# A hybrid attention block on eight cores: keys of two heads copied to SBUF, and the order of gate pieces, score steps and turned copies changed

### What is the reference?

```python
h = rmsnorm(x, g_mix)
q_a, k_a, v_a, lr_a, gate_a, q_b, k_b, v_b, gate_b, m_a, m_b = split(h @ w_in)
log_a = log_sigmoid(lr_a @ w_alpha + b_alpha) / 16
# branch A: 4 heads, chunks of 64, decays exp(cumsum(log_a)), past and same-chunk future
o_a = rmsnorm(gla(q_a, k_a, v_a, log_a)) * silu(gate_a)
# branch B: 8 heads, weight w_ts = sigmoid(z_ts) * prod_{s<j<t} (1 - sigmoid(z_tj)), s < t
o_b = stick_breaking(q_b, k_b, v_b) * silu(gate_b)
x = x + (sigmoid(m_a) * (o_a @ w_out_gla) + sigmoid(m_b) * (o_b @ w_out_sb)) @ w_out
x = x + sigmoid(rmsnorm(x) @ w_pg) * (p @ w_pe)
return rmsnorm(x)
```

### What was edited?

It keeps the computation and moves these: keys of heads 2 and 3 go to PSUM in halves and are copied to SBUF by ScalarE (`keep_keys`); GLA scores take the areas A and B by turns; logits 1 to 3, score steps, gate pieces and weight turns get other places in TensorE's order; ScalarE's and VectorE's orders follow; the first key piece is split in two parts; GLA weighing of slice 0 goes ahead of `w0`.

```diff
-    EARLY_GATE = 3
-    GATE_AFTER = {1: [3], 3: [4], 5: [5], 7: [6, 7]}
-    stream_rows("ga", "w_in", GA, range(EARLY_GATE))
-    for h in range(SH):
-        stream_rows("wkt", "wk_t", 0, [h])
-        stream_rows("ga", "w_in", GA, GATE_AFTER.get(h, []))
+    GATE_AHEAD = 6
+    stream_rows("ga", "w_in", GA, range(GATE_AHEAD))
+    stream_rows("wkt", "wk_t", 0, range(SH))
+    stream_rows("ga", "w_in", GA, range(GATE_AHEAD, KD))
...
-            result(("scores", h), "A", 2)
+            result(("scores", h), "AB"[h % 2], 2)
...
# TensorE
                     if k == 0:
+                        pe.wait_ge(key_low, 1)
+                    if k == 1:
                         is_split(piece_of["ka", 0])
...
             for k in range(KD):
-                if k == KD // 2:
-                    gate_logits(1)
                 mm = multiply("qa", k, hTo, [at("qa")[:, 0:QKW]], QKW)
             fills(mm, "qa")
+            gate_logits(1)
...
-                    if half == 1 and k >= 1:
-                        score_steps(0, 2 * (k - 1), 2 * k)
-            score_steps(0, 2 * (KD - 1), SCORE_STEPS)
...
                     key_step(3, half, k)
-                    if (half, k) == (0, 0):
+                    if (half, k) == (1, 0):
                         gate_logits(3)
-                    n = KD * half + k - 4
+                    n = KD * half + k - 1
                     if n >= 0:
-                        score_steps(1, 2 * n, 2 * n + 2)
+                        score_steps(0, n, n + 1)
...
                 half_piece("qb", i, hTo)
-                if i < 3:
-                    score_steps(2, 5 * i, 5 * i + 5)
-                if i >= 4:
-                    score_steps(3, 4 * (i - 4), 4 * (i - 4) + 4)
+                if i < 5:
+                    score_steps(1, 3 * i, 3 * i + 3)
+                else:
+                    score_steps(2, 3 * (i - 5), 3 * (i - 5) + 3)
...
             transpose_half("qbT", 0, qnb)
-            for i in range(EARLY_GATE):
+            for i in range(GATE_AHEAD):
                 first_gate_piece(i)
-            is_taken(pe, ("qb", 1))
-            transpose_half("qbT", 1, qnb)
+                if i < 2:
+                    score_steps(2, 3 * i + 9, 3 * i + 12)
+                else:
+                    score_steps(3, 4 * (i - 2), 4 * (i - 2) + 4)
+                if i == 2:
+                    is_taken(pe, ("qb", 1))
+                    transpose_half("qbT", 1, qnb)
             for h in range(SH):
                 for k in range(KD):
                     key_query(h, k)
-                for i in GATE_AFTER.get(h, []):
-                    first_gate_piece(i)
+            for i in range(GATE_AHEAD, KD):
+                first_gate_piece(i)
...
+            TURN_IN = {3: 0, 4: 1, 6: 2}
             for i, g in enumerate(GROUPS):
                 if i == NB - 2:
                     gate_pieces(GATES[0:1])
-                sb_scores(g, i - 3 if i >= 3 else None)
-            gate_pieces(GATES[1:2])
-            turn_weights(NB - 3)
+                sb_scores(g, TURN_IN.get(i))
+            turn_weights(3)
+            gate_pieces(GATES[1:3])
+            turn_weights(4)
...
             weigh_sb(0, "w1", 1)
-            turn_weights(NB - 2)
-            gate_pieces(GATES[2:3])
-            turn_weights(NB - 1)
+            turn_weights(5)
             gate_pieces(GATES[3:4])
+            turn_weights(6)
+            turn_weights(7)
+            pe.wait_ge(at_low, NB)
+            weigh_gla(0)
             is_taken(pe, ("w", 1, 0))
             is_taken(pe, ("w", 0, 0))
             weigh_sb(0, "w0", 0)
-            pe.wait_ge(at_low, NB)
-            weigh_gla(0)
...
# ScalarE
+            def keep_keys(h, half):
+                is_full(act, ("k", h, half))
+                frees(copy(kept[h - KEYS_KEPT][:, half * BANK:(half + 1) * BANK], at(("k", h, half))[:, :]),
+                      ("k", h, half))
...
+            keep_keys(3, 1)
+            is_full(act, ("scores", 0))
+            decays(2)
...
             take_queries(0)
             high_parts("qb", KD - 1)
+            is_full(act, ("scores", 1))
+            decays(3)
...
# VectorE, the stick-breaking chain
+            for i in range(4):
+                norm_scores(i)
+                if i:
+                    low_pieces("gb", i - 1)
+                if i == 2:
+                    low_slice(0)
+                if i == 3:
+                    low_weights(0)
+                sum_logs(i)
+            norm_scores(4)
+            low_weights(1)
+            zero_behind(6)
+            low_pieces("gb", 3)
+            norm_scores(5)
+            sum_logs(4)
+            sum_logs(5)
...
```

More of the change, by code:

```diff
@@ L123, in weight_plan @@
     stream_halves("pg", "w_ple_gate")
-    return pieces, piece_of, HALF_ORDER, ends_of, GATES, gates_of, EARLY_GATE, GATE_AFTER, LATE_1, LATE_2
+    return pieces, piece_of, HALF_ORDER, ends_of, GATES, gates_of, GATE_AHEAD, LATE_1, LATE_2
 def by_partition(w):
@@ L170, in hybrid_block @@
     Q_SCALE = float(P) ** -0.5
-    pieces, piece_of, HALF_ORDER, ends_of, GATES, gates_of, EARLY_GATE, GATE_AFTER, LATE_1, \
+    pieces, piece_of, HALF_ORDER, ends_of, GATES, gates_of, GATE_AHEAD, LATE_1, \
         LATE_2 = weight_plan(D, QKW, RANK, GH, DV, PK)
@@ L182, in hybrid_block @@
                ("ple", 1): ("pe", 1)}
-    KEYS_IN_TURNS = 2
-    last_of.update({("ka", h): ("k", h) if h != KEYS_IN_TURNS else ("k", h, 1) for h in range(GH)})
+    KEYS_KEPT = 2
+    last_of.update({("ka", h): ("k", h) if h < KEYS_KEPT else ("k", h, 1) for h in range(GH)})
     last_of.update({("wkt", h): ("qp", h) for h in range(SH)})
@@ L282, in hybrid_block @@
     qna = place("qna", [P, QKW], R1 + 62)
-    qnb = place("qnb", [P, D], R1 + 24)
+    qnb = place("qnb", [P, D], R1 + 52)
+    kept = [place(f"kept{i}", [P, T], R1 + at_) for i, at_ in enumerate((52, 24))]
     AT = place("AT", [P, NB * (NB * GW + GW)], R2)
@@ L374, in hybrid_block @@
         turn("qa")
-        turn(("k", KEYS_IN_TURNS, 0))
+        turn(("k", KEYS_KEPT, 0))
         turn("qaT")
-        result(("k", KEYS_IN_TURNS, 1), "T1")
+        result(("k", KEYS_KEPT, 1), "T1")
+        turn(("k", KEYS_KEPT + 1, 0))
+        turn(("k", KEYS_KEPT + 1, 1))
         for h in range(GH):
@@ L386, in hybrid_block @@
         for h in range(SH):
-            result(("qp", h), "BA"[h % 2], 1, 2)
+            result(("qp", h), "AB"[h % 2], 1, 2)
         for i, g in enumerate(GROUPS):
             result(("z", g), "AB"[i % 2])
[L390 to L395, removed]
+        for g in GROUPS:
+            if g == 2:
+                turn(("w1", 0))
+            for r in range(len(w_rounds(g))):
+                turn(("w", g, r), True)
+        turn(("ah", 0), True)
         turn(("w0", 0))
-        turn(("ah", 0), True)
         for k in range(1, KD):
@@ L648, in _ @@
             pool.wait_ge(alpha_in, 16)
+            is_full(pool, "ss")
             g.tensor_scalar(walp[:, :], walp_raw[:, :], 1.0, 1.0, ALU.mult, ALU.mult).then_inc(alpha_part, 1)
@@ L734, in key_half @@
             def key_half(h, half):
-                return at(("k", h, half)) if h == KEYS_IN_TURNS else at(("k", h))[:, half * BANK:(half + 1) * BANK]
+                return at(("k", h, half)) if h >= KEYS_KEPT else at(("k", h))[:, half * BANK:(half + 1) * BANK]
             def key_step(h, half, k):
@@ L743, in key_step @@
                                   stop=k == KD - 1 and (a, b) == PASSES[-1])
-                if k == KD - 1 and h == KEYS_IN_TURNS:
+                if k == KD - 1 and h >= KEYS_KEPT:
                     fills(mm, ("k", h, half))
@@ L860, in _ @@
                     key_step(2, half, k)
-                    if (half, k) == (0, 1):
+                    if (half, k) == (0, 2):
                         is_taken(pe, "qa")
@@ L1177, in _ @@
             x_high_part(0)
-            high_parts("ka", 0)
+            n0 = piece_of["ka", 0]
+            piece_in(act, n0)
+            copy(HIGH[high_slot[n0]][:, 0:P], raw(n0)[:, 0:P]).then_inc(key_high, 1)
+            copy(HIGH[high_slot[n0]][:, P:D], raw(n0)[:, P:D]).then_inc(w_high, 1)
+            done[0] = n0 + 1
             for k in range(1, KD):
@@ L1260, in _ @@
             frees(copy(qna[:, :], at("qa")[:, 0:QKW], query_rs), "qa")
+            gate_logs(1)
             decays(0)
@@ L1263, in _ @@
             frees(copy(qaT[:, :], at("qaT")[:, :]), "qaT")
-            high_parts("ka", 3)
+            keep_keys(2, 0)
             gate_logs(2)
             decays(1)
-            high_parts("qb", 0)
-            take_off(0)
-            decays(2)
+            keep_keys(2, 1)
             high_parts("qb", 1)
+            keep_keys(3, 0)
             gate_logs(3)
             high_parts("qb", 2)
-            take_off(1)
-            decays(3)
+            keep_keys(3, 1)
+            is_full(act, ("scores", 0))
+            decays(2)
             high_parts("qb", 3)
-            high_parts("qb", 4)
-            take_off(2)
```

(200 more changed lines are left out.)

22 lines of the change are left out of this document (9 added, 13 removed).

### What did one profiled run look like?

How to read it: one execution, slowest core, us unless ns; L and a number is a source line. 1 busy time by engine, 2 the same in 40 slices (tenths; PEclk the granted TensorE clock), 3 DMA queues, 4 the chain that set the end, 5 groups by cost and what they waited for, 6 DMA issues and landing times.

```text
span 441.8 us, 6295 instructions; the slowest of 8 cores (425.6 to 441.8 us)
## 1 busy us (share of the span) xinstructions
PE 404.9 (92%) x2160; PEld 351.8 (80%) x2160; DVE 258.4 (58%) x319; ACT 230.1 (52%) x346; POOL 26.6 (6%) x18
## 2 busy tenths in 40 slices
PE   0999898999979999999899999999999998986982
PEld 0668677888969989999779989899999987864772
DVE  2893689687437605655666363504324169867974
ACT  2973785554345505567484272312324488546675
POOL 1020030000000010000101110201110000000000
PEclk9989996899988888898799898999999988889897
DMA  6991320003858820004113655822447789898601
GB/s 199 330 324 53 99 93 0 1 1 134 267 167 254 260 111 1 0 2 143 47 49 109 224 191 169 257 70 89 142 139 256 273 245 289 274 296 282 233 1 48
DMA packets 19273, 67.68 MB, mean 153 GB/s; under 512 B 2265, under 2 KB 2905, under 8 KB 19242
## 3 DMA queue, kind: packets, MB, share of 16 engines
q1 hardware_dynamic: 18810, 67.01, 46.8%
q10 hardware_dynamic: 432, 0.27, 0.2%
HBM read 66.74 MB, written 0.52 MB: 152 GB/s over the span
## 4 chain that ended last, share of the span: by engine, by line
PE 73%; ACT 10%; DVE 8%; issue 5%; DMA 2%; POOL 0%; ACTq 0%; DVEq 0%; SPq 0%; POOLq 0%
PE psT L989 11%; PE psC L697 7%; PE psT L1000 7%; PE psB L741 5%; PE psB L722 3%; PE psB L1010 3%; PE psA L741 3%; PE psC L922 3%; PE psA L959 3%; PE psA L1021 3%; PE psT L722 3%; PE psB L959 2%; DVE LOW L618 2%; PE psC L722 2%; PE psT L756 2%
## 5 line engine op out<-in xcount | busy, mean ns | idle before, releaser
L618 DVE TENSOR_TENSOR LOW<-RAW,HIGH 128x1024 fp32r<-128x1024 f32 x74 | 87.4, 1217 | 12.6 <-ACT HIGH L1107 12.3
L1107 ACT ACTIVATE HIGH<-RAW 128x1024 fp32r<-128x1024 f32 x74 | 74.5, 1054 | 4.0 <-DMA RAW<-in_tiles 3.7
L989 PE MATMUL psT<-WT,hnh 128*128 128x512 f32 (+1 forms) x192 | 50.5, 350 | 0.3 <-DVE WT L1488 0.3
L989 PEld LDWEIGHTS psT<-WT,hnh 128*128 128x128 f32 x192 | 34.4, 191 | 5.1 <-issue 0.5
L1488 DVE TENSOR_TENSOR ahl<-psT,ahh 128x512 fp32r<-128x512 f32 x8 | 5.5, 692 | 50.9 <-ACT ahh L1107 50.9
L989 PE MATMUL psT<-WT,hnl 128*128 128x512 f32 (+1 forms) x96 | 33.5, 349 | 0.0
L959 PE MATMUL psA<-HT,QP 128*128 128x512 f32 (+1 forms) x144 | 33.2, 389 | 0.0
L661 POOL TENSOR_TENSOR hnf<-hnf,small 128x1024 f32<-128x1024 f32 x8 | 17.6, 2197 | 251.4 <-DMA hnf<-in_x_slices 251.4
L697 PE MATMUL psC<-HIGH,hTo 128*128 128x512 f32 x96 | 30.6, 420 | 0.0
L959 PEld LDWEIGHTS psA<-HT,QP 128*128 128x128 f32 x144 | 27.1, 217 | 3.9
L959 PE MATMUL psB<-HT,QP 128*128 128x384 f32 (+2 forms) x144 | 28.2, 350 | 0.0
(11 more groups left out here) (230 smaller groups left out, 907.0 us busy)
## 6 DMA issues: line engine op xcount, KB each, us to landing
RAW<-in_tiles SPq DMA_DIRECT2D x106, 512.0 KB, 5.5
xin<-in_x_t SPq DMA_DIRECT2D x8, 512.0 KB, 11.8
hnf<-in_x_slices SPq DMA_DIRECT2D x8, 512.0 KB, 4.9
xo<-in_x_own_t SPq DMA_DIRECT2D x1, 512.0 KB, 16.6
ggla<-in_g_gla_out SPq DMA_DIRECT2D x1, 512.0 KB, 3.7
xo<-in_x_own SPq DMA_DIRECT2D x1, 512.0 KB, 5.5
gfin<-in_g_final SPq DMA_DIRECT2D x1, 512.0 KB, 7.2
out_rows<-res SPq DMA_DIRECT2D x1, 320.0 KB, 2.2
```

The source lines that it names most:

```text
L618: ins_of(LOW[raw_slot[n]][:, :], raw(n)[:, :], HIGH[high_slot[n]][:, :].bitcast(F32), ALU.subtract).then_inc(w_low, 1)
L989: mm = t.matmul(at((name, k))[:, (g - 4 * half) * P:BANK], h_, WT[:, g:4 * half + 4, j, b, :], start=j == 0 and (a, b) == PASSES[0], stop= ...
L1107: return s.activation(out_, in_, ACT.Copy, scale=scale)
```

### What were the times without the change?

| | |
|---|---|
| median of 3 runs | 439.51 us (438.63 to 439.77) |
| profiled execution | 443.3 us, span 441.8 us on core 6, the slowest |
| spans of the eight cores | 425.6 (core 3) to 441.8 us |
| mean granted TensorE clock | 0.904 (core 6), 0.969 (core 3) |
| TensorE matmul busy | 404.9 us, 92% of the span |
| VectorE, ScalarE, GpSimd busy | 258.4, 230.1, 26.6 us (58, 52, 6%) |
| DMA | 67.68 MB, mean 153 GB/s |
| chain that ended last | TensorE 73%, ScalarE 10%, VectorE 8%, issue 5%, DMA 2% |

### What happened to the run time?

The edit saved 3.3% of the run time.

The kernel after took 424.56 us (424.16 to 425.02, 4 runs), the kernel before 439.56 us on the same chip; the ratio is 0.9667 (95% interval 0.9637 to 0.9696), 15 us less.

A forecast was written before the change was run, and what follows sets the result against it. The prediction took TensorE, busy for 92% of the span, to set the end, so only its gaps and clock could give time. It summed 7 + 1 + 3 - 2 - 1 = 8 us, so 431.5 us, range 424.5 to 438.5.

The forecast's parts named there:

- the term for the clock: Behind the 1.2 and 2.6 us gaps, full clock would take 4.8 and 1.7 us less; half counted, 3 us gain.
- the one for new waits: Charges against the gain: 2 us for key queries without gate pieces between them, 1 us for waits not seen.
- Seven of 7.9 us of gaps: Four core 6 gaps before second gate's logits, first score step, first gate piece, weight turning: 7 of 7.9 us won.
- One us for the first key piece: At the first key piece, now split in two: 1 us gain.
- Two us for bare key queries: Eight heads' key queries without gate pieces between, ScalarE and VectorE emptying each head, one more gate piece split: 2 us loss.
- one for waits not seen: No place named: 1 us loss charged for waits not foreseen.
- The way to the other side: Key queries stall TensorE, slow clock costs 5 us; head 2's decays put back 6 us of gaps: 443 us; slower 0.10.

### Why the time fell by 15 us where 8 were forecast

The forecast was 431.5 us, with faster as by far the likeliest; the kernel took 424.56 us against 439.56. The direction and the places were right, the term for the clock was less than half of what it measured, and the one for new waits was too hopeful. The range was 424.5 to 438.5 us, so the time lies inside it by only 0.06 us, which is luck.

**The main cause is the place of head 0's score steps.** Before, they stood between the key steps of head 2, where TensorE had to wait for VectorE, 1.2 us on core 6 and 1.5 to 1.8 on the others; 1 to 3 us behind that wait seven of eight cores fell to 1.2 GHz for 10 us (a granted clock of 0.52 from 70 to 80 us on core 6). The change sets them a key head later, there is no wait, and no core falls there.

Two experiments size this. With the wait of the old kernel filled by six repeated matmuls and nothing else changed, two runs took 428.0 and 428.4 us instead of 435.0, and on another chip the ratio was 0.990 (0.980 to 1.000), 5.6 us: so 5.6 to 7 of the 15 us, the largest single part, with an interval that is wide. With the score steps alone put back in the changed kernel, the ratio went from 0.967 to 0.995, about 12 us, or 8.7 in plain times; the two were on different chips. That is more than the old kernel lost at this place, since the wait was now 2.4 us and all eight cores fell, for 10 to 14 us. On core 3 the stage from the query projection to the score products took 105.1 us with the steps put back and 92.8 in the kernel after; TensorE's idle time makes 3.9 us of the difference (7.8 against 3.9) and its busy time at the lower clock 8.4 (97.3 against 88.9). Of the rest of the 15 us the last part of the change, told below, is 2.3 to 3.2. What is left, about 5 to 7 us, was not taken apart; the waits of 2.1 and 2.6 us before the second gate's logits and the first gate piece, which went as well, are the likeliest.

**It is the gap that starts the fall, not the small matrices.** With the gap of the old kernel filled, and the score steps where and as dense as they were, the clock stayed at 1.00 from 60 to 80 us on every traced core. With the steps dense but no gap ahead of them, the changed kernel kept its gain (ratio 0.968). How long the fall lasts seems to hang on what follows: behind the waits of 2.1 and 2.6 us, with few or no small matrices after them, it was 3.4 us, and behind the shorter one, with the score steps after it, 10. No run varies that alone. The gap doesn't bring a fall every time: in the old kernel core 3 waited 1.6 us and kept its clock, and with the last part alone cores 0 and 7 did. As the time is that of the slowest of eight cores, a fall that hits most of them sets it. The Trainium skill, TensorE: Matmul & The Clock Gate, in "What's actually happening", says that "the default state is throttled, and activity releases the throttle". The falls behind the waits agree; but by busy time TensorE was fully active during the stretch (10.00 of 10.00 us), and the clock still took 10 us to come back while the score steps were interleaved.

**The term that was mis-sized: "The gaps go, but small score matrices stay between the key steps, so I count half: 3 us".** This is what the higher clock was to bring, half of 4.8 and 1.7 us. The mechanism was named, and nothing showed that half would stay. The stretch at 1.2 GHz went wholly, which alone is 4.8 us on core 6, and filling its gap measured 5.6 to 7 us on the slowest core. TensorE's busy time on core 6 fell by 18.8 us for the same 2160 matmuls, 12.4 of them in the last three stages, much of it from a second lower level (below) that had no term in the sum; on core 3, which had no stretch at 1.2 GHz at 70 us, it fell by 3.8.

**Seven of 7.9 us of gaps: right gross, not net.** All four waits went. But idle time on core 6 went only from 36.9 to 36.4 us, and on core 3 from 39.3 to 34.5: other waits came in their place.

**One us for the first key piece, split in two: about right.** The stage up to the first query projection is 0.7 us shorter on core 6 and 1.2 on core 3; no run has the split alone.

**Two us for bare key queries and one for waits not seen: too little.** TensorE waited 3.5 us at the key queries on core 6, 2.2 of it at once where the one gate piece is split in the middle, and 3.0 us for the low parts in the first column slices (2.2 and 0.8), behind work of ScalarE and VectorE that now comes after the score chain. That is 6.5 us against 3 charged.

**The last part, with the score chain first and turned copies later, is small.** Put alone into the old kernel it gave 2.3 us of 435 (ratio 0.9946, 0.9910 to 0.9981), and about 3.2 us on top of the rest: it takes away waits of 2 to 5 us and puts back 3.

**The way to the other side came in small.** The forecast feared that the bare key queries would stall TensorE at every head and let its clock fall for 10 us, and that head 2's decays would put back 6 us of gaps: 443 us. The queries stalled by 3.5 us, and behind the 2.2 us at their end two of the eight cores, the two slowest of that execution, fell to 1.2 GHz from about 139 us on, for 3.4 us, which costs about 1.7. No wait for the decays is among those of TensorE.

**What stays open is the second lower level.** On the first chip core 6 ran at 0.81 in many stretches of the kernel before (its score stage at 0.87 on average); in the kernel after that stage ran at 1.00, and stretches at 0.81 stayed elsewhere, as from 52 to 62 us. The Trainium skill, the same page, in "Seeing it yourself", tells of a peak-current limiter that takes a whole die to 13/16 of the clock, 0.81, when three or more of its cores run dense matmuls. The level agrees; that it takes the whole die does not: in the kernel before, from 250 to 260 us, cores 0 and 1 were at 0.81 and cores 2 and 3 of the same die at 1.00. On the second chip no traced core was held at 0.81, with TensorE just as busy (91% of the span with dense score steps), and the ratio there, 0.968 for the kernel with dense score steps, is nearly the same as 0.967. So a gain of this size doesn't need it. Whether fewer gaps also make it rarer, or whether it is the chip's and the run's, wasn't tried: the kernel before was traced on the first chip only.

### What carries over to other kernels?

- Price a short wait of TensorE by the granted clock of the 10 us behind it, not by its own length: here a wait of 1.2 to 1.8 us was followed by 10 us at half the clock, and filling it with useless matmuls won 5.6 to 7 us.
- Where the work ahead of a wait is being shortened too, ask whether the wait grows: in the kernel with the score steps put back, where a wait of 2.1 us upstream was gone, it was 2.4 us instead of 1.2 to 1.8. Put a consumer of a slow chain so far back that what it needs is there even after all of the gains ahead of it.
- Compare the clock and the instruction count of a window, over all cores, and not busy time alone: in the kernel with the last part alone, 61 matmuls against 36 in the same 10 us, both with TensorE busy for 10.00.

### What did the runs show of the hardware?

- A fall to 1.2 GHz for 10 to 14 us followed waits of only 1.2 to 2.4 us: on seven of eight cores in the kernel before, on six with the last part alone, and on all eight with the score steps put back. It came on no traced core of the four kernels without such a wait at that place (the kernel after, the one with all but the last part, the one with dense score steps and the old one with the gap filled).
- Behind the wait of 2.1 us before the second gate's logits three, four, six and six of eight cores fell in four executions (the kernel before, the last part alone, and the gap filled, twice), for 3.4 us.
- In one execution of one kernel two cores without the 10 us stretch took 420.0 and 420.3 us, and the six with it 426.3 to 430.1 us, on the same instructions; the six also had a shorter fall at 120 us.
- The kernel before took 439.6, 435.0 and 435.9 us on three chips, a spread of 1%, more than the last part of this change brings.
